# A hybrid decoder step: the load queue sends weights before its other work, and four pieces of attention and convolution work move by a step

### Which function is being tuned?

```python
h = rmsnorm(x); z = h @ w_in + b_in          # one wide projection, cut into q, k, v, gates
A: fox attention, 8 heads x 64: softmax(q.k/8 + c_i - c_j) v, c = cumsum(log f)   # sample rows read cached pages
B: mLSTM memory, 4 heads x 128
C: w_oc( cb * dwconv3(cc * cx) )             # causal, width 3
x += w_o( sig(ga)*(A w_oa) + sig(gm)*(B w_om) + sig(gc)*C )
x += w_down( silu(dwconv3(w_a h2) + b) * (w_b h2) )
x += sig(rmsnorm(x) w_pg) * (p w_ple)
# outputs: x for both groups, the new k, v, log f, and the states of B and of both convolutions
```

### What does the change do?

1. The second wait in `load` is gone. Steps' transfers of job c-3 used to be issued in iteration c after that wait; now those of job c-4 are issued right behind the load of job c.
2. The forget rows (`cumb`, each head's cumulated row repeated on 128 partitions) were stored and fetched in one go, with a wait for the store between. Now the store is issued behind job 14's load, the rows of heads 0 to 3 behind job 15's, those of heads 4 to 7 behind job 18's, and VectorE waits for the second part only at head 4.
3. The prompt's values and keys used to be sent out together at step 3; now the values go at step 3, the keys at step 5.
4. The key pages of the first two sequences, fetched at steps 35 and 38, are both fetched at step 36; the first value pages at step 41 in place of 42.
5. ScalarE and VectorE empty the bank of attention outputs at t = 12 + 8f in place of 13 + 8f.
6. The convolution of a tile, all in one step (8, 10, 18, 20), makes its product rows one step earlier (7, 9, 17, 19).
7. The first of two semaphores for the memory states covers 2 sequences and the second 6, in place of 4 and 4.

```diff
             def load(c):
                 if c >= 4:
                     sp.wait_ge(gemm_done, c - 3)
                 sp.dma_start(of_chunk(raw, c), weights(c, P)).then_inc(w_landed[c % 4], 16)
-                if c >= 4:
-                    sp.wait_ge(gemm_done, c - 2)
...
-            def before(step):
+            def since(step):
                 if step == 3:
-                    tokens_out()
-                if step == 35:
+                    values_out()
+                if step == 5:
+                    keys_out()
+                if step == 36:
                     first_keys()
-                if step == 38:
-                    page_rows("cache_k", kp[1], kp_in[1], 1)
-                if step == SAMPLE0 + 1:
+                if step == SAMPLE0:
...
-            def forget_rows():
-                sp.wait_ge(cum_ready, 1)
-                sp.dma_start(cum_rows, ncum[:, 0:TP]).then_inc(cum_stored, 16)
-                sp.wait_ge(cum_stored, 16)
-                for g in range(2):
-                    sp.dma_start(cumb[g][:], cum_rows[4 * g:4 * g + 4, :].unsqueeze(0).broadcast_to([P, AH // 2, TP])).then_inc(cumb_in, 16)
+            def forget_rows(g):
+                if g == 0:
+                    sp.wait_ge(cum_moved, 16)
+                sp.dma_start(cumb[g][:], cum_rows[4 * g:4 * g + 4, :].unsqueeze(0).broadcast_to([P, AH // 2, TP])).then_inc(cum_high_in if g else cum_moved, 16)
...
                 if c == JC + 2:
-                    forget_rows()
-                for step in STEP_OF.get(c - 3, ()):
-                    before(step)
+                    sp.wait_ge(cum_ready, 1)
+                    sp.dma_start(cum_rows, ncum[:, 0:TP]).then_inc(cum_moved, 16)
+                if c in (JC + 3, JC + 6):
+                    forget_rows((c - JC) // 3 - 1)
+                for step in STEP_OF.get(c - 4, ()):
+                    since(step)
...
-                f, rest = divmod(t - 13, 8)
+                f, rest = divmod(t - 12, 8)
...
+                if n in (7, 9, 17, 19):
+                    if n == 7:
+                        dve.wait_ge(u_ready, 1)
+                    conv_rows((7, 9, 17, 19).index(n))
                 if n in (8, 10, 18, 20):
-                    if n == 8:
-                        dve.wait_ge(u_ready, 1)
                     conv_taps((8, 10, 18, 20).index(n))
```

More of the change, by code:

```diff
@@ L391, in build @@
         outs, tok_out = sem("outs"), sem("tok_out")
-        cum_stored, cumb_in, scores_done, sc_ready, nmax_ready, exp_done, rinv_ready, probs_ready = (
-            sem(n) for n in ("cum_stored", "cumb_in", "scores_done", "sc_ready", "nmax_ready", "exp_done", "rinv_ready", "probs_ready"))
+        cum_moved, cum_high_in, scores_done, sc_ready, nmax_ready, exp_done, rinv_ready, probs_ready = (
+            sem(n) for n in ("cum_moved", "cum_high_in", "scores_done", "sc_ready", "nmax_ready", "exp_done", "rinv_ready", "probs_ready"))
         pt_done, pt_copied, pv_done, o_hi, o_lo = (sem(n) for n in ("pt_done", "pt_copied", "pv_done", "o_hi", "o_lo"))
@@ L407, in build @@
             sem(n) for n in ("kw_ready", "cp_done", "cp_copied", "nt_done", "nt_copied", "qn_ready", "sqk_done", "sdec_ready", "sdexp_done", "ssum_done"))
-        c_in, c_store = [sem(f"c_in{i}") for i in range(2)], sem("c_store")
+        c_in, c_store = [sem("c_in_first"), sem("c_in_rest")], sem("c_store")
         ctr_done, ctr_copied, inter_done, kown_ready, cadd_done, cnew_ready, n_new_ready = (
@@ L480, in page_rows, with values_out @@
                     sp.dma_start(ring[:, j, :], d[name][bass.ds(page[b * PAGES + j], 1), :, 0].rearrange("a s h e -> (a s) (h e)")).then_inc(landed, 16)
-            def tokens_out():
+            def values_out():
                 sp.wait_ge(small_ready, 1)
@@ L490, in tokens_out, with keys_out @@
                     sp.dma_start(lf_rows, lf_tok[0:rows, b, :]).then_inc(outs, 16)
+            def keys_out():
                 for b in range(TB):
@@ L509, in first_keys @@
                 sp.wait_ge(exp_done, 4 * AH)
-                page_rows("cache_k", kp[0], kp_in[0], 0)
-            def before(step):
+                for b2 in range(2):
+                    page_rows("cache_k", kp[b2], kp_in[b2], b2)
+            def since(step):
                 if step == 3:
-                    tokens_out()
-                if step == 35:
+                    values_out()
+                if step == 5:
+                    keys_out()
+                if step == 36:
                     first_keys()
-                if step == 38:
-                    page_rows("cache_k", kp[1], kp_in[1], 1)
-                if step == SAMPLE0 + 1:
+                if step == SAMPLE0:
                     sp.wait_ge(pv_done, 2 * AH)
@@ L547, in before @@
                     for b in range(NBATCH):
-                        sp.dma_start(c_st[:, b], d["state_mlstm_C"][b, 0].rearrange("h v k -> v h k")).then_inc(c_in[b // 4], 16)
+                        sp.dma_start(c_st[:, b], d["state_mlstm_C"][b, 0].rearrange("h v k -> v h k")).then_inc(c_in[b >= 2], 16)
                     sp.wait_ge(cp_copied, 2)
@@ L1322, in memory @@
                     b = r - 23
-                    pe.wait_ge(c_in[b // 4], 64)
+                    pe.wait_ge(c_in[b >= 2], 96 if b >= 2 else 32)
                     if b == 0:
@@ L1519, in _, with conv_rows @@
             us = u_c[:, :, 2 + TP:UW].rearrange("p f (b t) -> p f b t", b=NBATCH)
-            def conv_taps(f):
+            def conv_rows(f):
                 evicted(dve, AT_JOB[("cc", f)])
@@ L1529, in conv_taps @@
                 dve.tensor_copy(c_last[:, f, 2:18].rearrange("p (b r) -> p b r", b=NBATCH), us[:, f, :, NEW:NEW + 2]).then_inc(clast_ready, 1)
+            def conv_taps(f):
+                y = cc[:, f, :]
                 for j in (2, 1, 0):
@@ L1563, in prompt @@
                     if t == 0:
-                        dve.wait_ge(cumb_in, 32)
+                        dve.wait_ge(cum_moved, 32)
+                    if h == AH // 2 and b == QB - 1:
+                        dve.wait_ge(cum_high_in, 16)
                     dve.tensor_tensor(sc[:, t % 2, 0:w], psum[:, 4 + t % 2, 0:w], cumb[h // 4][:, h % 4, 0:w], ALU.add).then_inc(sc_ready, 1)
```

### Where does the old version spend its time?

One profiled execution on the slowest core, in us unless ns is written; L12 is line 12 of the kernel. 1 busy time (PEld: TensorE's weight loads), 2 busy tenths in 40 slices (PEclk: granted clock), 3 DMA queues, 4 the chain that ended last, 5 costly groups with the idle time before them and its releaser, 6 DMA issues.

```text
span 1324.5 us, 21832 instructions
## 1 busy us (share of the span) xinstructions
PE 1260.6 (95%) x9137; PEld 1183.2 (89%) x9137; DVE 590.0 (45%) x916; ACT 403.5 (30%) x648; POOL 542.2 (41%) x315
## 2 busy tenths in 40 slices
PE   5999898997899999999999999999999999999996
PEld 4999788896787889887998999999999999999995
DVE  3100556420100122773653555877417771373386
ACT  5233343432233323324232343212112121123432
POOL 5333454452222212423433365555435553455630
PEclk9999999998999999999989999999999999999998
DMA  7678843365777617346537242232222322222322
GB/s 174 56 84 132 142 55 42 48 88 141 144 164 147 144 35 118 66 56 117 92 37 155 80 121 65 81 91 84 80 80 83 92 82 80 80 65 64 96 64 78
DMA packets 196103, 122.71 MB, mean 93 GB/s; under 512 B 10780, under 2 KB 184164, under 8 KB 195332
## 3 DMA queue, kind: packets, MB, share of 16 engines
q1 hardware_dynamic: 194934, 120.03, 44.7%
q0 software_dynamic: 784, 1.22, 0.3%
q10 hardware_dynamic: 288, 0.07, 0.0%
HBM read 113.91 MB, written 7.39 MB: 92 GB/s over the span
## 4 chain that ended last, share of the span: by engine, by line
PE 84%; DVE 6%; DMA 4%; issue 2%; ACT 2%; SPq 1%; POOL 0%; DVEq 0%; ACTq 0%
PE psum L1081 22%; PE psum L1082 22%; PE psum L1086 22%; DMA raw<-in_w_in 3%; PE psum L1193 1%; PE psum L1107 1%; PE psum L1202 1%; PE psum L1109 1%; PE psum L1108 1%; PE psum L1242 1%; DVE sq L1482 1%; PE psum L1148 1%; PE psum L1160 1%; PE psum L1219 1%; PE psum L1168 1%
## 5 line engine op out<-in xcount | busy, mean ns | idle before, releaser
L623 POOL TENSOR_TENSOR w_lo<-raw,w_hi 128x1024 fp32r<-128x1024 f32 (+3 forms) x180 | 402.2, 2235 | 656.0 <-ACT w_hi L768 655.3
L1081 PE MATMUL psum<-a_hi,w_hi 128*128 128x288 f32 x1760 | 492.0, 305 | 3.8 <-ACT w_hi L768 2.6
L1082 PE MATMUL psum<-a_lo,w_hi 128*128 128x288 f32 x1760 | 480.8, 298 | 0.0
L1081 PEld LDWEIGHTS psum<-a_hi,w_hi 128*128 128x128 f32 x1760 | 337.1, 192 | 12.5 <-issue 8.6
L1082 PEld LDWEIGHTS psum<-a_lo,w_hi 128*128 128x128 f32 x1760 | 337.3, 192 | 1.5 <-issue 1.2
L768 ACT ACTIVATE w_hi<-raw 128x1024 fp32r<-128x1024 f32 (+3 forms) x180 | 173.1, 961 | 520.8 <-PE psum L1086 426.0
L1086 PE MATMUL psum<-a_hi,w_lo 128*128 128x288 f32 x1760 | 269.5, 295 | 0.0
L1086 PEld LDWEIGHTS psum<-a_hi,w_lo 128*128 128x128 f32 x1760 | 246.2, 188 | 0.0
L1081 PE MATMUL psum<-hid_hi,w_hi 128*128 128x288 f32 x352 | 96.0, 299 | 4.3 <-DVE hid_lo L1809 4.3
L1082 PE MATMUL psum<-hid_lo,w_hi 128*128 128x288 f32 x352 | 95.6, 297 | 0.0
L1774 DVE TENSOR_TENSOR xT<-psum,xT 128x576 f32<-128x576 f32 x32 | 24.2, 757 | 123.5 <-PE psum L1086 119.9
(11 more groups left out here) (408 smaller groups left out, 1780.1 us busy)
## 6 DMA issues: line engine op xcount, KB each, us to landing
raw<-in_w_in SPq DMA_DIRECT2D x64, 512.0 KB, 8.6
raw<-in_w_up SPq DMA_DIRECT2D x44, 512.0 KB, 3.7
kp<-in_cache_k SPq DMA_DIRECT2D x32, 256.0 KB, 4.5
vp<-in_cache_v SPq DMA_DIRECT2D x32, 256.0 KB, 4.3
raw<-in_w_down SPq DMA_DIRECT2D x16, 512.0 KB, 4.0
xs<-in_x_prompt SPq DMA_DIRECT2D x8, 512.0 KB, 8.5
raw<-in_w_o SPq DMA_DIRECT2D x8, 512.0 KB, 4.1
raw<-in_w_ple_gate SPq DMA_DIRECT2D x8, 512.0 KB, 4.1
```

Of the source, the lines that this page charges most:

```text
L623: pool.tensor_tensor(of_chunk(w_lo, c), of_chunk(raw, c), w_hi[:, c % 2, 0:kt, :].bitcast(F32), ALU.subtract).then_inc(lo_ready, 1)
L1081: pe.matmul(dst, w_hi[:, slot, k, :], xhi[:, at_tile[k], cols], start=(k == 0), stop=False)
L1082: pe.matmul(dst, w_hi[:, slot, k, :], xlo[:, at_tile[k], cols], start=False, stop=False)
```

### What were the times without the change?

| what | before |
| --- | --- |
| TensorE (PE) busy | 1260.6 us (95%) |
| VectorE (DVE) busy | 590.0 us (45%) |
| GpSimd (POOL) busy | 542.2 us (41%) |
| ScalarE (ACT) busy | 403.5 us (30%) |
| mean granted TensorE clock | 0.982 |
| DMA | 122.71 MB, mean 93 GB/s |

### Did it help?

The edit saved 1.5% of the run time.

The changed kernel takes 1311.63 us (median of 4 runs, 1310.49 to 1314.79) against 1332.13 us of the kernel before in 4 runs (1328.81 to 1336.37). The ratio is 0.9852, with a 95% interval from 0.9826 to 0.9878.

What follows compares the result with a forecast made beforehand. TensorE was taken to bound the kernel, running almost without gaps, so only gaps could be won back: 7 + 2 + 6 = 15 us, from 1329.85 to about 1315 us, between 1308 and 1323 us.

Steps and rivals of the forecast that it cites:

- the first gap: TensorE idle at 157 to 162 us, waiting 4.9 us for transposed probabilities behind a late weight load: 7 us off.
- the second gap: TensorE's 7.0 us wait for the first key pages; issuing both halves together takes 6 us off, slow clock included.
- small waits: Waits around the first gap, with the second of three waits for transposed probabilities: about 2 us off.
- slow passes: Right after the gap at 157 to 162 us, products and half-clock passes: estimated 2 us more.
- The load now goes ahead of all this: The weight load that left at 139.29 us, behind values and keys, leaves some 10 us sooner.
- three waits for probabilities: TensorE's waits for transposed probabilities: longest 4.9 us; the second, also behind a convolution, shrinks; the third stays.
- TensorE waits 7.0 us for the first key pages: Second half issued from 296.60 us; issued together it leaves about 6 us sooner; bandwidth may keep 1 or 2 us.
- counted as nothing: Moving the values' emptying and the semaphore of the memory states: no gain forecast.
- The sum: Whole kernel: 7 + 2 + 6 = 15 us off, from 1329.85 to about 1315 us.
- The way to the other side: Queue full around 110 to 160 us, transfers trade places, VectorE's new waits add: 1334 us; no separate chance given.

### Why was the prediction right?

**Main cause.** The time came out as forecast, and the mechanism of the first and larger gap was right; that of the second was not. ScalarE works in order. Around the first gap of the kernel before it sat on the landings of weight loads that SyncE had sent late, behind forget rows, values and keys, and what TensorE needed next from ScalarE and VectorE came late; the second gap hung on such a landing too, as its rows below show. With only the order of the loads changed in the kernel before, ScalarE's waits for weights from 126 to 172 us fell from 14.5 to 1.8 us, and the kernel took 1324.17 us in place of 1333.58 us. With the order and the convolution as before, and only the other parts of the change kept, it took 1316.83 us in place of 1332.55 us: most of the gain does not need the order, as long as the load leaves early in another way. There the long stretches of transfers were cut and the keys sent two steps later; this run also has the parts that act on the second gap.

By the last prompt scores (the products of queries and keys) the trace of the changed kernel is 12.2 us ahead of before (277.0 against 264.8 us); with the order alone it is 8.4 us (268.6 us), with neither order nor split 6.0 us (271.0 us), with the split convolution alone 1.3 us (275.7 us). These single traces hold some luck of the clock: behind two later waits a stretch of TensorE's work takes 7.9 us at full clock and 9.4 to 10.4 us otherwise. With that taken off, as an estimate, it is 12.2, 6.8, 6.7 and 2.2 us, and making the convolution whole again in a kernel whose load is free costs 5.9 us, or 4.3 us without the new order. By the medians the split is worth 4.6 us alone (1327.98 against 1332.55 us) and 5.7 or 3.7 us with the load free, so the times do not show that its worth hangs on the load.

**The convolution was long in part because of GpSimd.** Before, it held VectorE for 7.3 us, from 152.35 to 159.63 us; with the load free and the convolution whole it took 4.0 us. One tap of 0.75 us took 2.75 us, beside a weight remainder that GpSimd made:

```profile
156.68 2.75 DVE L1536 SCALAR_TENSOR_TENSOR cc<-u_c,cols,cc 128x512 f32<-128x512 f32 x1
156.53 2.35 POOL L623 TENSOR_TENSOR w_lo<-raw,w_hi 128x1024 fp32r<-128x1024 f32 x1
```

In the changed kernel the like happens to the product rows of the next tile, which take 2.81 us from 151.86 us, when VectorE is through with the scores and TensorE does not wait for it. How much of the split's worth is this, and how much the shorter block, no run separates.

**The first gap was put at 9 us: 7 us for itself, 2 us for small waits. It was 12.2 us.** The place and the mechanism were right, but for GpSimd's part, which the prediction did not see. Mis-sized were the terms: the waits at 117 and 132 us gave 2.0 us, the gap itself with its slow passes 8.1 us by 168 us, the rest up to the last scores 2 us more.

**"The load now goes ahead of all this" was named as the step that frees ScalarE. It is one of two that do.** With SyncE's second wait put back into the changed kernel, so that step transfers go ahead of the load again, the kernel took 1313.17 us, a ratio of 0.9850 against 0.9852 with the order changed. Sending the keys two steps later lets the load leave at 133.09 us in place of 139.29 us, and ScalarE's waits for weights from 126 to 172 us fall from 14.5 to 2.4 us. The order is worth 9 us alone and nothing measurable beside the rest: two remedies for one delay do not add up.

**Of TensorE's three waits for probabilities the third was said to stay, the second to shrink.** So it was: the second went from 3.5 to 2.3 us (at 207.8 us after), the third stayed at 1.8 us (at 245.6 us).

**The second gap was put at 6 us, as a wait for key pages. It was 4.9 us, but it was mainly another wait.** Before TensorE transposes the first key pages, it also waits until VectorE has emptied the bank of attention outputs (`o_lo`), and VectorE waits for ScalarE (`ya_hi`). In the kernel before ScalarE got there only behind a rounding that sat on another weight load:

```profile
307.98 1.06 ACT L768 ACTIVATE w_hi<-raw 128x1024 fp32r<-128x1024 f32 x1 [3.49 <-DMA raw<-in_w_in]
308.94 0.58 ACT L845 ACTIVATE ya_hi<-psum 128x512 fp32r<-128x512 f32 x1
309.56 0.69 DVE L1578 TENSOR_TENSOR ya_lo<-psum,ya_hi 128x512 fp32r<-128x512 f32 x1 [5.30 <-ACT ya_hi L845]
310.46 1.94 PE L1193 MATMUL psum<-cst,kp 128*128 128x128 f32 x8 [6.99 <-issue]
```

The gap lasted from 303.47 to 310.46 us and ended 0.2 us after VectorE's subtraction, while the pages of the first half had landed by 295.8 us and the last page of the second at 306.2 us. After, the emptying is done before TensorE arrives, and only a wait for pages is left:

```profile
288.59 0.58 ACT L847 ACTIVATE ya_hi<-psum 128x512 fp32r<-128x512 f32 x1
...
293.65 0.66 PE L1195 MATMUL psum<-cst,kp 128*128 128x128 f32 x4 [1.94 <-DMA kp<-in_cache_k]
```

So the step that failed here is that TensorE waits 7.0 us for the first key pages. Issued together, the pages did not come much sooner either: the last one landed 29.2 us after the last scores before, and 28.8 us after them in the changed kernel, as the eight issues took 8.36 us in place of 1.93 and 4.18 us. The emptying was moved ahead by a step in the change and counted as nothing; it stands on the path that ended the gap. With the second wait put back and the emptying early, a wait of 3.0 us was left there, ended by the emptying once more, behind a rounding that had waited 6.1 us for its weights; with the order of the loads alone it was 4.1 us. What early emptying and order give each, no run separates. That the 6 us came near 4.9 us is luck.

**The sum.** 15 us were forecast; 17.1 us are there at the first sums of the sample attention (332.7 against 315.6 us) and 14.7 us at the end of the profiled executions. That the sum fits so well is luck in part: the first gap gave 3.2 us more than forecast, the second 1.1 us less, and 2.4 us went back behind them. Ahead of the last stage 16.2 us are left; there 1.5 us go back, and the rows show where: TensorE is idle for 2 us of 3 in both kernels, and then its clock is granted in full in one and at 0.80 in the other (PE busy, PEld, DVE, ACT, POOL, PEclk, DMA share, GB/s). Before:

```profile
1246.00:1249.00 3.00, 1.02 (x8) 0.80 (x6) 1.87 (x2) 3.00 (x5) 2.32 (x1) 1.00 0.66 196
1249.00:1257.00 8.00, 7.90 (x57) 7.80 (x58) 0.66 (x1) 1.60 (x2) 4.34 (x3) 1.00 0.19 57
```

After:

```profile
1230.00:1233.00 3.00, 0.94 (x8) 0.71 (x6) 1.87 (x1) 3.00 (x5) 2.56 (x2) 0.98 0.69 201
1233.00:1241.00 8.00, 8.00 (x50) 8.00 (x51) 0.41 (x1) 1.36 (x2) 4.07 (x2) 0.80 0.19 56
```

The medians differ by 20.5 us, more than the traces' 14.7 us. The rest goes with the clock: of the 26 timed runs of the kernel before beside the other kernels, the four with a mean granted clock of 0.982 or 0.983 had spans of 1326.6 to 1327.3 us, the seventeen with 0.979 or less 1328.0 to 1333.4 us; the profiled one had 0.982. Where in those runs the clock fell is not in a trace and stays open.

**What was not tried.** The earlier emptying of the attention outputs and the memory states' semaphore were counted as nothing; neither was run alone, and the emptying bears on the second gap. Forget rows, values and keys were cut into parts together in every run that had it, so which of them frees the load is read from SyncE's queue only.

**The way to the other side,** that earlier loads and other transfers only trade places and both gaps stay (1334 us), did not come: from 120 to 180 us TensorE has no idle time after, while it was idle for 6.6 us before; of the second gap's 7.0 us, 1.9 us are left.

### What carries over to other kernels?

When a transfer queue serves loads and stores in order, look at what stands ahead of each load and which in-order engine sits on its landing; either sending the load first or cutting the stretch ahead of it will do, and doing both pays once. Undo one part of a change at a time from both ends before naming the part that did it. A wait that the profile puts down to "issue" has no cause yet: set its end against the landing of the transfer you suspect and against every other thing the same code waits for. Price a gap together with the passes at a lower clock behind it, but not as a certainty: here the clock fell behind some waits of about 2 us and not behind others.

### What did the runs show of the hardware that was not expected?

**VectorE waits for GpSimd at single operations.** Beside the tap shown above, in the changed kernel one small addition takes 2.23 us in place of 0.29 us, just while GpSimd makes a weight remainder. VectorE's timeline:

```profile
203.66 2.23 DVE L1577 TENSOR_TENSOR sc<-sc,cst 128x128 f32<-128x128 f32 x1
```

GpSimd's:

```profile
203.35 2.39 POOL L625 TENSOR_TENSOR w_lo<-raw,w_hi 128x1024 fp32r<-128x1024 f32 x1 [2.02 <-ACT w_hi L770]
```

It ends 0.15 us after GpSimd's operation; TensorE's wait at 207.8 us stands behind it. At 241.39 us the same addition takes 2.36 us beside GpSimd's operation of 241.20 us, and the wait at 245.6 us follows. The Trainium skill, "GPSIMD Engine Reference", in its table of specifications, says that GpSimd's SBUF interfaces are shared with VectorE, with contention for VectorE instructions that have two SBUF inputs; the addition has two, and the trace agrees. These two waits are all that is left of the first kind.

**The clock after like gaps differs.** Behind the wait that ends near 208 us the changed kernel gets 0.61 of the clock for 4 us:

```profile
208.00:212.00 4.00, 4.00 (x23) 2.99 (x20) 2.33 (x6) 0.87 (x3) 1.10 (x2) 0.61 0.00 0
```

In the run with the key pages fetched at their old steps the same wait ends near 207 us, and the clock stays full:

```profile
207.00:211.00 4.00, 3.77 (x30) 3.05 (x31) 2.16 (x6) 0.91 (x4) 1.40 (x2) 1.00 0.00 0
```

From the scores near 208 us to the next but one this is 18.5 us against 17.0 us (208.4 to 226.9, and 207.8 to 224.8 us). Differences of 1 or 2 us between traces of like kernels can be this alone.

**Issuing can be slow.** The eight transfers of the key pages take SyncE 8.36 us in the changed kernel and 3.99 us in the run that put back the second wait and the whole convolution; why is not shown.
